# A delta-rule decoder layer on eight cores: decay sums right behind the gates, tiles begun once q and k are through, k and v turned at the third level

### Which function is being tuned?

```python
SEQ, D_MODEL, HEADS, HEAD_DIM = 2048, 1024, 4, 128
qkv = silu(causal_depthwise_conv(qkv, dn_conv_w))     # width 4
q, k = l2norm(q), l2norm(k)
g = -exp(dn_a_log) * softplus(a + dn_dt_bias)         # a, b: columns of the projection
beta = sigmoid(b)

g_cum = cumsum(chunks(g), axis=-1)
decay = exp(where(tri_incl, g_cum[..., :, None] - g_cum[..., None, :], -inf))
m = where(tri_strict, einsum('nbhid,nbhjd->nbhij', k_beta, k) * decay, 0.0)
t_inv = triangular_solve(m + eye, eye)
u = t_inv @ v_beta
w = t_inv @ (k_beta * exp(g_cum))
attn = einsum('nbhid,nbhjd->nbhij', q, k) * decay

def step(state, inp):                                  # scan over the chunks
    v_new = u_c - w_c @ state
    o_c = (q_c * exp(g_c)) @ state + a_c @ v_new
    k_dec = k_c * exp(g_last - g_c)
    return state * exp(g_last) + k_dec.T @ v_new, o_c
```

### What does the change do?

- `gb` steps 0 to 3 (softplus, the log decays, the cumulative sums on TensorE, and the exponential of a group's last sum) move from behind chunk 7 to right behind the group's gates: steps 0 to 2 on the three ticks after them, step 3 at five ticks or more. The parts that need the norms of k (its logarithm and exponential, the scales) become steps 4 to 6, 9 to 11 ticks behind chunk 7.
- A tile may start 11 ticks after chunk 7; only step 11 still waits for chunk 11 (v).
- The turning of k and v (eight transposes, two scalings on VectorE) moves from step 2 to step 11, the third level, and the scaling of q and k by their decay from step 8 to step 12. Steps 11 and 24 keep off ticks that turn the normed input.
- The first round has 26 ticks instead of 30, and the aim of the delta rule begins 0.05 of a group earlier (START 0.55 instead of 0.6).

```diff
+TURN_STEP = 11
 NSET = 3
 NPD = 4
 
-START = 0.6
+START = 0.55
 CHAIN = 0.75
 
...
@@ -155,17 +156,15 @@
                 tk.put(1, 1 + j, ("q", idx, 0, 3 + j))
             tk.put(1, 4, ("q", idx, 0, 6))
             tk.put(1, 5, ("q", idx, 0, 7))
-            group_at[g] = max(group_at.get(g, 0), tk.now + 5)
+            if c == 11:
+                value_at[g] = tk.now + 5
             if c < 8 and c % 2 == 1:
                 tk.put(1, 6, ("ssq", g * 4 + c // 2, 0, 0))
                 tk.put(1, tk.room(7), ("ssq", g * 4 + c // 2, 0, 1))
             if c == 7:
                 for k in range(3):
-                    tk.put(1, 10 + k, ("gb", g, 0, k))
-                lag = tk.room(13)
-                for k in range(3):
-                    tk.put(1, lag + k, ("gb", g, 0, 3 + k))
-                group_at[g] = max(group_at[g], tk.now + lag + 2)
+                    tk.put(1, 9 + k, ("gb", g, 0, 4 + k))
+                group_at[g] = tk.now + 11
         elif kind == "z":
...
+            turn_at.add(tk.now + base + 2 * gap + 2)
             tk.put(0, base + 2 * gap + 3, ("ht", t0 // 2, 0, 1))
 
-    banks = Banks()
...
@@ -200,12 +200,12 @@
             k = done[t]
             if left == 0 or k == DN_STEPS or t / 4.0 + CHAIN * k / DN_STEPS >= aim:
                 continue
-            if group_at.get(t // GT, now) >= now or (k == GATE_STEP and gate_at.get(t, now) >= now):
+            if group_at.get(t // GT, now) >= now or (k == TURN_STEP and value_at.get(t // GT, now) >= now) or (k in (TURN_STEP, 24) and now in turn_at) or (k == GATE_STEP and gate_at.get(t, now) >= now):
                 continue
             if (t >= NSET and done[t - NSET] < DN_STEPS) or (k == 19 and t > 0 and done[t - 1] <= 21) or not banks.step(t, k):
                 continue
             tk.put(2, 0, ("dn", t, 0, k))
-            done[t] += 1
+            done[t] += 2 if k == 1 else 1
             left -= 1
             if k == DN_STEPS - 1:
...
@@ -220,6 +220,9 @@
         if more:
             tk.put(0, 0, ("gates", r, 0, 0))
             tk.small.add(tk.now)
+            for k in range(3):
+                tk.put(1, 1 + k, ("gb", r, 0, k))
+            tk.put(1, tk.room(5), ("gb", r, 0, 3))
             units += spread([("q", r * 12 + c, 0) for c in range(12)], 0, 0.5)
         if r > 0:
             units += spread([("z", i, 0) for i in range(4 * r - 4, 4 * r)], 0, 0.7)
@@ -231,7 +234,7 @@
         side = [[("lnb", t, 0, k)] for t in range(TB) for k in range(7)] if not more else []
         if side:
             side.append([("lnb", t, 0, 7) for t in range(TB)] + [("h2", 0, 0, 0)])
-        n_tick = 2 * (len(units) + (8 if r > 1 else 2)) if r > 0 else 30
+        n_tick = 2 * (len(units) + (8 if r > 1 else 2)) if r > 0 else 26
         t0 = tk.now
...
@@ -807,12 +810,6 @@
                         for h, hs in enumerate(heads()):
                             i = pe.matmul(ps[:, hs], lhsT=B.grep[:, hs], rhs=tri, start=(h == 0), stop=True, skip_group_check=True)
                         i.then_inc(inc, 1)
-                    elif step == 2:
-                        pe.wait_ge(qk_dve, 12 * (g + 1))
-                        t_free(T1_USE, T1_USE.index(("dn", t)), False)
-                        for c in range(8):
-                            i = pe.transpose(ptbs[1][:, c * 128:(c + 1) * 128], qkv[:, 4 + c, cols], ident)
-                        i.then_inc(inc, 1)
                     elif step == 3:
                         pe.wait_ge(*act_mark(t, "egr"))
                         if t == 0:
@@ -822,6 +819,7 @@
                             i = pe.matmul(ps[:, hs], lhsT=ident, rhs=masks[:, 7, :], start=False, stop=True, skip_group_check=True)
                         i.then_inc(inc, 1)
                     elif step == 4:
+                        pe.wait_ge(qk_dve, 12 * g + 8)
                         ps = bank("kk")
                         for h, hs in enumerate(heads()):
                             i = pe.matmul(ps[:, hs], lhsT=qkv[:, 4 + h, cols], rhs=qkv[:, 4 + h, cols])
@@ -845,6 +843,12 @@
                             for hs in heads():
                                 i = pe.matmul(ps[:, hs], lhsT=B.BT[:, hs], rhs=B.X[:, hs])
                             i.then_inc(inc, 1)
+                            if step == TURN_STEP:
+                                pe.wait_ge(qk_dve, 12 * (g + 1))
+                                t_free(T1_USE, T1_USE.index(("dn", t)), False)
+                                for c in range(8):
+                                    i = pe.transpose(ptbs[1][:, c * 128:(c + 1) * 128], qkv[:, 4 + c, cols], ident)
+                                i.then_inc(inc, 1)
                         else:
                             pe.wait_ge(*dve_mark(t, "Y%d" % k))
                             if k > 1:
...
@@ -1013,18 +1017,20 @@
                         act.activation(out=ax, in_=ax, func=AF.Exp, scale=-1.0).then_inc(gb_act, 1)
                         act.wait_ge(gb_act, GBA * idx + 1)
                         act.activation(out=ax, in_=ax, func=AF.Ln, bias=1.0).then_inc(gb_act, 1)
-                        act.wait_ge(sm_act, SM_AT[("ssq", 4 * idx + 3)])
-                        act.activation(out=Lk.rearrange("p (t h) -> p t h", t=4), in_=ss[:, 16:32].rearrange("p (h t) -> p t h", t=4), func=AF.Ln, bias=EPS).then_inc(gb_act, 1)
-                        act.wait_ge(gb_act, GBA * idx + 3)
-                        old_group(act, idx, "ov")
-                        act.activation(out=G.vks.rearrange("p (t c) -> p t c", t=4)[:, :, 4:8], in_=Lk.rearrange("p (t h) -> p t h", t=4), func=AF.Exp, scale=0.5).then_inc(gb_act, 1)
                     elif step == 3:
                         act.wait_ge(ring_pe, ring_done(kind, idx, part))
                         act.copy(out=GG, in_=ring_bank(kind, idx, part)[:, 0:32]).then_inc(sm_act, 1)
-                    elif step == 5:
+                        act.wait_ge(sm_act, SM_AT[("gb", idx)])
+                        old_group(act, idx, "ov")
+                        act.activation(out=G.egl, in_=GG[:, 16:32], func=AF.Exp).then_inc(gb_act, 1)
+                    elif step == 4:
+                        act.wait_ge(sm_act, SM_AT[("ssq", 4 * idx + 3)])
+                        act.activation(out=Lk.rearrange("p (t h) -> p t h", t=4), in_=ss[:, 16:32].rearrange("p (h t) -> p t h", t=4), func=AF.Ln, bias=EPS).then_inc(gb_act, 1)
+                        act.wait_ge(gb_act, GBA * idx + 4)
+                        act.activation(out=G.vks.rearrange("p (t c) -> p t c", t=4)[:, :, 4:8], in_=Lk.rearrange("p (t h) -> p t h", t=4), func=AF.Exp, scale=0.5).then_inc(gb_act, 1)
+                    elif step == 6:
                         act.wait_ge(gb_pool, GBP * idx + GBP)
                         act.activation(out=G.vks.rearrange("p (t c) -> p t c", t=4)[:, :, 0:4], in_=Lk.rearrange("p (t h) -> p t h", t=4), func=AF.Exp).then_inc(gb_act, 1)
-                        act.activation(out=G.egl, in_=GG[:, 16:32], func=AF.Exp).then_inc(gb_act, 1)
                 elif kind == "z" and step == 2:
                     act.wait_ge(ring_pe, ring_done(kind, idx, part))
                     pre_free(act, "z", idx)
...
@@ -1272,12 +1278,7 @@
                     B, G, inc = DNS[t % NSET], GRP[g % 2], d_dve[t % NSET]
                     qkv = qkvT[g % 2]
                     cols = slice(t % GT * 128, (t % GT + 1) * 128)
-                    if step == 2:
-                        dve.wait_ge(*pe_mark(t, "tr"))
-                        dve.wait_ge(gb_act, GBA * (g + 1))
-                        for c, dst in enumerate((v4(B.kdec), qkv[:, 8:12, cols])):
-                            dve.tensor_tensor(out=dst, in0=v4(ptbs[1][:, c * 512:(c + 1) * 512]), in1=bc_inner(G.vks[:, t % GT * 8 + c * 4:t % GT * 8 + c * 4 + 4]), op=ALU.mult).then_inc(inc, 1)
-                    elif step == 4:
+                    if step == 4:
                         dve.wait_ge(*pe_mark(t, "kk"))
                         dve.wait_ge(*act_mark(t, "DT"))
                         dve.tensor_tensor(out=B.BT, in0=set_bank(t, "kk"), in1=B.DT, op=ALU.mult).then_inc(inc, 1)
@@ -1294,9 +1295,14 @@
                         k = (step - 5) // 2
                         dve.wait_ge(*pe_mark(t, "y%d" % k))
                         dve.tensor_tensor(out=v4(B.Y), in0=v4(set_bank(t, "y%d" % k)), in1=bc_mid(masks[:, k, :]), op=ALU.mult).then_inc(inc, 1)
-                    elif step == 8:
+                        if step == TURN_STEP:
+                            dve.wait_ge(*pe_mark(t, "tr"))
+                            dve.wait_ge(gb_act, GBA * (g + 1))
+                            for c, dst in enumerate((v4(B.kdec), qkv[:, 8:12, cols])):
+                                dve.tensor_tensor(out=dst, in0=v4(ptbs[1][:, c * 512:(c + 1) * 512]), in1=bc_inner(G.vks[:, t % GT * 8 + c * 4:t % GT * 8 + c * 4 + 4]), op=ALU.mult).then_inc(inc, 1)
+                    elif step == TURN_STEP + 1:
                         dve.wait_ge(*act_mark(t, "egr"))
```

(20 more changed lines are left out.)

### What does the profiler show before the change?

How to read it: one execution, slowest core, us unless ns; L and a number is a source line. 1 busy time by engine, 2 the same in 40 slices (tenths; PEclk the granted TensorE clock), 3 DMA queues, 4 the chain that set the end, 5 groups by cost and what they waited for, 6 DMA issues and landing times.

```text
span 1120.8 us, 21597 instructions; the slowest of 8 cores (1108.5 to 1120.8 us)
## 1 busy us (share of the span) xinstructions
PE 901.8 (80%) x7024; PEld 573.4 (51%) x7024; DVE 588.0 (52%) x1030; ACT 512.8 (46%) x1115; POOL 173.3 (15%) x401
## 2 busy tenths in 40 slices
PE   0165787877778987788776985999999999999996
PEld 0132455544445554455542653666666666666663
DVE  1058488765886788776763331434343433434332
ACT  0366577745677576666753322232323323242311
POOL 5133222312121111221113100000000000000000
PEclk9998799898999999999997997999999999999999
DMA  9999456545001000083006996202010100101000
GB/s 162 180 178 160 67 109 85 59 67 85 20 21 38 2 2 1 1 114 40 1 1 73 165 158 93 75 1 77 1 65 11 58 20 30 47 19 58 1 38 38
DMA packets 45323, 67.89 MB, mean 61 GB/s; under 512 B 4000, under 2 KB 33824, under 8 KB 45216
## 3 DMA queue, kind: packets, MB, share of 16 engines
q0 software_dynamic: 35424, 38.82, 26.4%
q1 hardware_dynamic: 9792, 27.70, 7.6%
HBM read 96.93 MB, written 8.39 MB: 94 GB/s over the span
## 4 chain that ended last, share of the span: by engine, by line
PE 56%; issue 11%; ACT 10%; DMA 9%; DVE 9%; POOL 3%; another core or an unknown queue 1%; DVEq 1%; ACTq 0%; POOLq 0%
PE pb L918 19%; PE pb L937 15%; PE pb L759 10%; DMA arena<-w_ff 4%; DMA arena<-w_ada 4%; PE pb L771 2%; DMA arena<-w_out 2%; ACT arena L955 1%; ACT arena L952 1%; DVE arena L1214 1%; ACT arena L999 1%; PE pb L855 1%; PE pb L859 1%; PE pb L846 1%
## 5 line engine op out<-in xcount | busy, mean ns | idle before, releaser
L759 PE MATMUL pb<-arena 128*128 128x512 bf16 x896 | 240.1, 398 | 35.3 <-ACT arena L999 23.6
L918 PE MATMUL pb<-arena 128*128 128x256 bf16 x2048 | 230.1, 273 | 15.6 <-DMA arena<-w_ff 13.9
L937 PE MATMUL pb<-arena 128*128 128x512 bf16 x1024 | 228.5, 379 | 0.5 <-DMA arena<-w_ff 0.5
L918 PEld LDWEIGHTS pb<-arena 128*128 128x128 bf16 x2048 | 200.8, 98 | 46.6 <-issue 16.3
L1101 ACT ACTIVATE arena<-pb 128x512 f32<-128x512 f32 x128 | 76.5, 597 | 274.1 <-PE pb L918 256.0
L1340 DVE TENSOR_TENSOR arena<-arena 128x512 bf16<-128x512 f32 x128 | 87.6, 691 | 191.5 <-ACT arena L1101 191.5
L937 PEld LDWEIGHTS pb<-arena 128*128 128x128 bf16 x1024 | 99.5, 98 | 111.7 <-issue 1.0
L759 PEld LDWEIGHTS pb<-arena 128*128 128x128 bf16 x896 | 81.8, 101 | 109.9 <-issue 56.3
L1214 DVE SCALAR_TENSOR_TENSOR arena<-arena 128x512 f32<-128x512 f32 x144 | 108.1, 759 | 33.5 <-ACT arena L999 23.7
L1385 POOL TENSOR_SCALAR arena<-arena 128x1 f32<-128x1 f32 x64 | 14.3, 223 | 511.5 <-ACT arena L952 211.1
L771 PE MATMUL pb<-arena 128*128 128x512 bf16 x256 | 67.7, 400 | 21.5 <-DVE arena L1263 9.0
(11 more groups left out here) (161 smaller groups left out, 1188.7 us busy)
## 6 DMA issues: line engine op xcount, KB each, us to landing
arena<-x SPq DMA_DIRECT2D x32, 512.0 KB, 4.3
arena<-w_ff POOLq DMA_DIRECT2D x16, 1024.0 KB, 40.3
arena<-w_ada POOLq DMA_DIRECT2D x12, 1024.0 KB, 16.9
out<-arena SPq DMA_DIRECT2D x16, 512.0 KB, 3.0
arena<-w_in POOLq DMA_DIRECT2D x7, 1024.0 KB, 76.5
arena<-w_out POOLq DMA_DIRECT2D x2, 1024.0 KB, 14.5
arena<-b_ada SPq DMA_DIRECT2D x4, 256.0 KB, 10.0
arena<-w_post SPq DMA_DIRECT2D x2, 256.0 KB, 12.9
```

What stands on the lines that cost most here:

```text
L759: i = pe.matmul(ps, lhsT=lhsT, rhs=rhs, start=(kc == 0), stop=(kc == 7))
L918: i = pe.matmul(pbanks[n % 2][:, j * 256:(j + 1) * 256], lhsT=w[:, kc, c0:c0 + 128], rhs=yT[:, kc, g * 256:(g + 1) * 256], start=(kc == 0) ...
L937: i = pe.matmul(pbanks[2 + 2 * t + nh], lhsT=hidT[b % 2][:, f, t * 128:(t + 1) * 128], rhs=ff2_s[:, fc, nh * 512:(nh + 1) * 512], start=(f ...
```

### What were the times without the change?

| | before |
|---|---|
| median of 3 runs | 1121.75 us (1120.97 to 1128.86) |
| the profiled execution | 1122.38 us, spans of the cores 1108.5 to 1120.8 us |
| busy on the slowest core | PE 80%, VectorE 52%, ScalarE 46%, GpSimd 15% |
| 620 to 1120 us (nearly all MLP) | PE 462.0 of 500 us busy, granted clock 0.98 |
| 100 to 130 us | PE 19.2, VectorE 16.3, ScalarE 17.5 of 30 us busy, granted clock 0.79 |
| 160 to 200 us | PE 30.5, VectorE 35.8, ScalarE 31.2 of 40 us busy, granted clock 1.00 |
| 320 to 360 us | PE 31.3, VectorE 29.7, ScalarE 30.0 of 40 us busy, granted clock 0.96 |
| 360 to 400 us | PE 34.8, VectorE 29.8, ScalarE 23.2 of 40 us busy, granted clock 1.00 |
| scaling of k or of v of a tile (VectorE, L1279, step 2) | 32 times, median 681 ns |

### What was predicted before the run?

Stage A's end was taken as set by PE's work and the waits between its pieces, with gains only from waits: 1121.75 - 8 - 2 - 4 + 3 - 1 = 1109.75, rounded to 1110 us, range 1099 to 1122.

### Did it help?

Slower: a run takes 1.2% more time than it did.

| | before | changed |
|---|---|---|
| median | 1121.87 us | 1134.69 us |
| ratio, 95% interval | | 1.0117 (1.0069 to 1.0164) |
| profiled execution | 1122.38 us | 1132.56 us |
| spans of the cores | 1108.5 to 1120.8 us | 1120.8 to 1131.0 us |
| ScalarE table loads on the slowest core | 9 | 16 |

The account below looks back on a forecast made before the run.

Parts of the forecast that it names:

- The moved tile steps: Stage A: 4 us won at tile starts by two scalings fewer, 1 us by the earlier aim.
- 3 - 5 - 10 = -12 us: Whole kernel: 3 us lost to table loads; 4 and 1 won by tile steps, 8 and 2 by the early chain.
- The gain of the early chain: First group: 8 us of PE's wait for log decays won, and some 2 us back from the clock.
- PE's wait of 8.87 us for the first sums: First group, after the last projection chunks: the early softplus chain runs during ring-bank waits, winning 8 of 8.87 us.
- Some 2 us back from the clock behind that gap: First group: a chunk's eight matmuls took 3.51 us instead of 1.89 after the pause; without it, some 2 us back.
- 4 us from two scalings fewer ahead of the first mask product of each tile: Tile starts: VectorE has 1.4 us less per tile before the product PE awaits; 4 us won over 16 tiles.
- 3 us for ten of table loads: ScalarE: two more loads a group, 10 us in all, delay releasing projection banks; 3 us lost, PE already waiting 13.9.
- 1 us from the earlier aim: Stage A rounds: steps move forward inside rounds fixed by the projection, output projections behind the last tile stay; 1 us won.
- The strongest way to the other side: Round starts: early chain's loads and GpSimd's wait hold PE about 4 us in each of four; near 1126; slower-by-over-1% chance 0.13.

Follow-up runs that it names:

- the run meant for the turn alone: Kernel before with k and v turned at step 11, q and k scaled at step 12, tiles started earlier, decay sums late, START 0.6: 1.0097 (1.0079 to 1.0115).

### Why was the prediction wrong?

**The outcome and its main cause.** The kernel became 1.17% slower (1.0117, 1.0069 to 1.0164), 13 us, where 1110 us and a gain of 12 us were forecast. The largest cost that a run shows is that of ScalarE's table loads. Splitting the decay chain gives it 16 instead of 9, since the softplus logarithm and the logarithm of k's norms no longer share a visit. With that early logarithm replaced by an exponential, so that the seven loads fall away and all else stays, the kernel took 1.0018 (1.0005 to 1.0031) of the time before: the loads are worth 11 of the 13 us, or 6 to 17 by the two intervals. In the profiled executions the first half of the kernel (stage A) was 568.3 us long with them and 555.9 us without, 12.4 us apart, and 552.9 us before.

The loads reach PE through two banks that projection chunks, decay sums and output projection fill in turn. PE can't fill a bank again before it has been emptied, a chunk's by ScalarE, and ScalarE goes through the early chain first. At the head of round 3 (a round is the stretch from one group's gates to the next) PE got from the gates to the chunk behind the sums in 15.2 us with the loads and 12.7 us without, and behind the longer wait two groups of four matmuls took 1.87 and 1.91 us instead of 1.03, at the lower clock: 4.9 us in all for two loads of 1.28 us. That is the dearest of four heads. Whether the loads cost more than their own 9.0 us in the whole kernel is not settled by 11 us with that interval, and with the same chain moved and the tile steps left in their old order taking them away saved 4 us (1.0043 to 1.0007).

**The second cause, further from the forecast than the first.** The moved tile steps (k and v turned at the third level, tiles begun before v is through, the aim by which tile steps are handed out 0.05 of a group earlier, START 0.55 instead of 0.6) were forecast to win 4 + 1 us. With the decay chain back in its old place they cost 0.70%, 8 us (1.0053 to 1.0087), most of it in round 2: 141.3 us instead of 132.8. The sum is 13 us and not more because the early chain without its loads is a gain in this order: 1.0070 with the chain late, 1.0018 with it early and free of loads, 6 us, but that step also starts the tiles 3 to 4 ticks earlier (a tick is one place in the list of steps) and shortens the first round by four ticks. So the forecast's 3 - 5 - 10 = -12 us stand against 11 + 8 - 6 = 13. Two steps of the prediction failed: the price of the table loads (3 us forecast, 11 measured) and, further off, the moved tile steps (5 us won in the forecast, 8 lost). The gain of the early chain came 4 us short.

**Step by step.**

- *PE's wait of 8.87 us for the first sums, of which 8 us were taken as won.* The wait went away, the time did not. Round 0 became 3.4 us shorter. The sums now stand at 67.3 us, where ScalarE works on the projection's banks, and PE waits 5.97 us behind them (one table load of 1.28 us is in it) and 2.95 us before the next gates. A gap was counted as a gain although PE had other in-order waits ready to take its place. Without the loads round 0 came to 50.4 us, 5.1 us less than before.
- *Some 2 us back from the clock behind that gap.* The eight matmuls behind the old gap took 3.51 us, and those behind the next gates now take 3.05 us. The clock was lost elsewhere: in round 2 the granted clock fell from 0.95 to 0.88 and PE was busy 6.6 us longer with nearly the same instructions (medians of the cores).
- *4 us from two scalings fewer ahead of the first mask product of each tile.* The sign was wrong. PE's wait for that product grew from 13.3 to 17.6 us (core 0). In the trace VectorE is never idle right before the product; it stands behind convolution taps and other tiles' products in VectorE's own order. The scalings were seldom what stood there: in the kernel before they are among the six VectorE instructions ahead of the product in 2 of 16 tiles. With the turn moved and the tiles begun earlier, but the old aim and the old decay chain, the kernel took 1.0097 of the time before; which of the two costs it was not separated.
- *3 us for ten of table loads.* The count of loads (eight forecast, seven measured) and their duration were right; the price was not. It was sized by PE's waits for ScalarE at the projection that were there before, 13.9 us in all, and not by asking what stood behind each load. It is 11 us here.
- *1 us from the earlier aim.* Alone, START 0.55 costs 1.30% and START 0.575 costs 2.10%. Behind the moved turn, with the decay chain late, it is no loss: START 0.55 gave 1.0070 where START 0.6 gave 1.0097. The tail became 6.3 us shorter in the changed kernel, but the aim alone made it 4.1 us longer (137.0 us against 132.9), so it isn't the aim's doing by itself.
- *The strongest way to the other side.* It named half of the mechanism: table loads and in-order waits at the head of every round, about 4 us each, 1126 us, with a chance of 0.13 for a loss of over 1%. The heads did lengthen, by 1.4 to 2.7 us each for the loads. That the tile steps themselves would cost was in none of its terms.

The Trainium skill, "ScalarE: Activation LUTs", section "Table sets: the hidden batching unit", gives the rule that the changed schedule breaks: batch calls by table set. The trace agrees. The exponential behind the logarithm (at 411.92 us on core 0) runs without a load of its own, and the tanh behind it, at 413.44 us, needs one. The same page of the Trainium skill, section "What ACT_TABLE_LOAD costs", gives about 1283 ns for the load, as the trace has it, and some 1380 ns more for a drain with every switch. The trace does not bear out the second part: the load at 405.81 us ends at 407.09 and the next activation starts at 407.10, and the one before it had ended at 405.73.

**What stays open.** Why a given order of tile steps is good or bad is not explained by one wait. Three values of one constant (START 0.6, 0.575, 0.55) gave 1, 1.0210 and 1.0130. The moved turn with earlier tile starts and the earlier aim cost less together (0.70%) than either alone (0.97% and 1.30%), and the loads cost 11 us in one order and 4 in the other. The traces show where the time sits (the mask product behind VectorE's queue, the ring of two banks, the lower clock behind some of the pauses), not a rule that would have given these numbers ahead. The turn without the earlier tile starts, and the shorter first round by itself, were not run. Whether the changed order with the early chain and both logarithms in one visit would win was not tried; that visit can't stand behind the gates, since k's norms are not there yet.

### What carries over to other kernels?

When engines follow one fixed list of steps, a removed wait is worth only what the next in-order waits leave of it: look at what the engine will stand at next, and price a small step (a table load, a 128x16 matmul that takes a turn in a two-bank ring) by what stands behind it in its queue, not by its own time: seven loads, 9.0 us of ScalarE, were worth 11 us in one order of steps and 4 in another. Splitting a chain of activations so that two logarithms part cost up to two table loads a group here, seven for four groups. A change that shifts the phase of such a list should be given a range as wide as the shift alone makes: here one constant of the list made up to 2%, without any work added. An experiment that takes one part of such a change back has to be checked in the list itself: here the run meant for the turn alone also began the tiles 4 to 6 ticks earlier.

### What did the hardware show that was not expected?

PE's busy time is not a constant of the program: the same 7024 matmuls were 901.8 us busy before and 912.2 us after, on the slowest core of each, and some pauses of a few microseconds are followed by stretches at the lower clock. In the ten microseconds at the head of round 3 on core 0 (410 to 420 us) of the changed kernel, with a pause of 2.72 us in them, the granted clock was 0.66:

```profile
410.00:420.00 10.00, 6.49 (x37) 4.10 (x38) 4.09 (x6) 5.01 (x10) 0.86 (x2) 0.66 0.01 3
420.00:430.00 10.00, 8.53 (x85) 5.32 (x82) 9.62 (x18) 7.64 (x24) 1.50 (x4) 1.00 0.00 0
```

Idle time on PE was therefore paid for about twice in round 2 on core 5: 5.1 us more idle and 5.6 us more busy. It is no fixed price: in round 1 the same core was idle 3.2 us longer and busy only 1.2 us longer, at nearly the same granted clock (0.93 and 0.92).
